# Waiting for the last six stores on the sync engine instead of on GpSimd

## The chip, the cores and the metric

The kernel runs on one core of a Trainium2 chip. The metric is the device time of one execution in microseconds, from the start of the program to its end, as the median of repeated runs. The profile of the kernel is one further execution, recorded by the hardware profiler.

A core has five engines, each with its own program: TensorE (PE, whose weight loads are listed as PEld), VectorE (DVE), ScalarE (ACT), GpSimd (POOL) and SyncE (SP). They meet through semaphores. A line "SPq" or "POOLq" in the profile is an instruction that the engine's sequencer handles by itself (a wait, a branch, a DMA issue, a drain).

## The reference, cut to what matters

The reference is one inference step of a small decoder: one RWKV-7 layer and one forgetting-attention layer, each between two half-weighted SwiGLU feed-forward blocks, for 256 prompt tokens and for 8 x 8 new tokens of sequences that have a cache.

```python
h = h + 0.5 * swiglu(rms_norm(h, g0), w_in0, w_out0)
h = h + mixer(rms_norm(h, gm))            # RWKV-7 in layer 0, attention in layer 1
h = h + 0.5 * swiglu(rms_norm(h, g1), w_in1, w_out1)
...
return (y_prompt, y_sample, k_prompt, v_prompt, logf_prompt, wkv_prompt, shift_prompt,
        k_sample, v_sample, logf_sample, wkv_sample, shift_sample)
```

Of the twelve outputs, `y_prompt` (256 x 1024) and `y_sample` (64 x 1024) are the trunk's result and are known last. The other ten (keys, values, forget values, states, shifts) are known far earlier and are stored while the work goes on.

## The kernel before, in words

All 320 tokens (256 + 64) stand side by side in the columns of a feature-major residual `h`, and every weight is brought in by slabs of 1 MB or less. The products are done three times each (lines 722 to 724: high part by high part, high by low, low by high), which makes TensorE the busiest engine. One program is written out per engine: `@block.sync` (line 540) issues nearly all DMAs, `@block.tensor` (705), `@block.scalar` (1555), `@block.vector` (2014) and `@block.gpsimd` (2794).

The end of the kernel goes like this. TensorE finishes the last feed-forward block (`ffn(3)`) and turns `h` back to token-major by 24 transposes (line 1552) into six PSUM banks: three groups of tokens (128, 128 and 64) by two halves of 512 features. VectorE copies banks 0, 2 and 4 (line 2791) and ScalarE banks 1, 3 and 5 (line 2011) to `y_tok` in SBUF. The sync engine waits for each copy in turn and issues one store for it (line 702); each store adds 16 to the semaphore `y_stored` when its data has landed.

GpSimd's program is short. It scales two small weights, masks some operands of the RWKV scan, issues the early stores and, in a loop of 8 times 8 (lines 2869 to 2873), the loads of the cached forget values. Its DMAs go through the queue that the profile calls software_dynamic; those of the sync engine go through hardware_dynamic. After the loop nothing is left for GpSimd but to wait for stores: six kinds that were issued long before, and last `y_stored`.

```python
            pool.wait_ge(S("logf_stored"), 32)
            pool.wait_ge(S("k_stored"), 48)
            pool.wait_ge(S("v_stored"), 48)
            pool.wait_ge(S("y_stored"), 96)
```

Of the kernel before, what the change touches and what calls it, by code (L numbers as in the profile page):

```python
# [250 lines left out]
def build(nc, A, O):  # L251
# [22 lines left out]
    with ExitStack() as ctx:  # L274
# [5 lines left out]
        def S(name):  # L280
            if name not in sems:
                sems[name] = ctx.enter_context(nc.semaphore(name))
            return sems[name]
# [257 lines left out]
        def _(sp):  # L541
# [156 lines left out]
            for i in range(6):  # L698
                t, g, j = first["y"] + i, i % 3, i // 3
                sp.wait_ge(*((act_freed, freed["a"][t + 1]) if i % 2 else (dve_freed, freed["d"][t + 1])))  # L700
                dst = O["y_prompt"][0, g * P:(g + 1) * P] if g < 2 else O["y_sample"].rearrange("b t d -> (b t) d")
                sp.dma_start(dst[:, j * 512:(j + 1) * 512], y_tok[0:P if g < 2 else TS, g, j * 512:(j + 1) * 512]
                             ).then_inc(S("y_stored"), 16)

        @block.tensor
        def _(pe):
# [849 lines left out]
        def _(act):  # L1556
# [43 lines left out]
            def ffn(n):  # L1600
# [3 lines left out]
                def ups(i):  # L1604
                    for j in range(4):
                        slot, _, value = slabs[s0 + j + 2]
                        act.wait_ge(S(f"slab{slot}"), i * 16 + value)
                        act.activation(part(s0 + j + 2, 1), raw(s0 + j + 2), ACT.Copy).then_inc(S("w_hi"), 1)  # L1608
                        if i is peeled and j == 0 and n != 2:
                            root_mean(f"ffn{n}")  # L1610
                        for mt in range(2):
                            if j % 2 == 0:
                                act.wait_ge(dve_freed, i * 8 + (d0 + 2 * j + mt + 1))
                                act.activation(sg[:, j + mt, :], sg[:, j + mt, :], ACT.Silu  # L1614
                                               ).then_inc(S("silu_ready"), 1)
                            else:
                                act.wait_ge(dve_freed, i * 8 + (d0 + 2 * j + mt + 1))
                                f = 2 * (j // 2) + mt
                                act.activation(hid_hi[:, bass.ds(i * 4 + f, 1), :], hid[:, bass.ds(i * 4 + f, 1), :],  # L1619
                                               ACT.Copy).then_inc(S("hid_hi"), 1)  # L1620
# [1174 lines left out]
        def _(pool):  # L2795
# [83 lines left out]
            pool.wait_ge(S("logf_stored"), 32)  # L2879
            pool.wait_ge(S("k_stored"), 48)  # L2880
            pool.wait_ge(S("v_stored"), 48)
            pool.wait_ge(S("y_stored"), 96)

def param_rows(inputs):
# [34 lines left out]
```

## Time and profile before

| | |
|---|---|
| median of 3 runs | 1607.17 us |
| lowest and highest run | 1606.51 and 1610.16 us |
| span of the profiled execution | 1605.8 us |
| median of the runs less that span | 1.4 us |
| PE busy | 1562.1 us (97%) |
| DVE, ACT busy | 974.1 us (61%), 688.6 us (43%) |
| POOL busy | 94.3 us (6%) |

The span goes from the first to the last instruction of the kernel. For the profiled execution no other time than its span is recorded, so what lies around the span (start and end of the program outside the kernel's instructions) is taken as the difference to the median, 1.4 us. "Busy" counts the work of the engines; waits, branches and drains are not in it, and the chain of waits on the page ends at the last piece of such work too.

### The profile page before, as it was taken

The numbers are of one execution on the slowest core, as the hardware profiler recorded it, in microseconds if no ns is written. First come the engines' busy times: TensorE is split into PE (matmuls) and PEld (weight loads), VectorE is DVE, ScalarE is ACT, GpSimd is POOL, SyncE is SP. The second block draws the span as 40 slices with busy tenths as digits, with TensorE's granted clock in tenths as the row PEclk, the third lists the DMA queues.
The fourth block names the chain that finished last, engine by engine and source line by source line (L and its number), as shares of the span: only waits on it lengthen the run. The fifth ranks groups of instructions, "written<-read, shape, count | busy, mean of one in ns | idle before, by whom it ended". The sixth has DMA issues, their size and how long they took to land.

```text
span 1605.8 us, 34794 instructions
## 1 busy us (share of the span) xinstructions
PE 1562.1 (97%) x14400; PEld 1470.5 (92%) x14400; DVE 974.1 (61%) x1539; ACT 688.6 (43%) x1048; POOL 94.3 (6%) x129
## 2 busy tenths in 40 slices
PE   7999999998999999999999999999999999999997
PEld 7999997997888899999999999999777769999997
DVE  6655436686886575554467655546767766655532
ACT  5443325564656544433343443333445544433321
POOL 0000000002322100000002430000000000000000
PEclk9999999999999999999999999999999999999999
DMA  7444452430100554444545544447689984444441
GB/s 234 157 155 139 141 180 68 153 109 16 30 17 18 165 170 157 145 137 154 163 128 181 164 151 142 144 153 256 232 308 385 387 289 132 140 149 157 142 154 53
DMA packets 207199, 255.02 MB, mean 159 GB/s; under 512 B 17858, under 2 KB 188114, under 8 KB 206946
## 3 DMA queue, kind: packets, MB, share of 16 engines
q1 hardware_dynamic: 203426, 247.64, 46.0%
q0 software_dynamic: 3648, 5.57, 1.4%
q8 instruction: 96, 1.57, 0.4%
q14 instruction: 29, 0.24, 0.0%
HBM read 246.84 MB, written 6.35 MB: 158 GB/s over the span
## 4 chain that ended last, share of the span: by engine, by line
PE 89%; DVE 7%; ACT 2%; issue 1%; DMA 1%; SPq 0%; DVEq 0%
PE ps L722 23%; PE ps L723 23%; PE ps L724 23%; PE ps L1017 4%; PE ps L1012 3%; PE ps L1358 3%; PE ps L1447 2%; PE ps L774 1%; DVE ring_r L2034 1%; DVE arena L2183 1%; PE ps L1442 1%; PE ps L1152 1%; PE ps L1168 1%; PE ps L1043 1%; PE ps L1374 0%
## 5 line engine op out<-in xcount | busy, mean ns | idle before, releaser
L722 PE MATMUL ps<-arena_r,ring_r 128*128 128x320 f32 (+1 forms) x2016 | 625.8, 310 | 0.0
L724 PE MATMUL ps<-arena_r,ring_r 128*128 128x320 f32 (+1 forms) x2016 | 623.3, 309 | 0.0
L2034 DVE TENSOR_TENSOR ring_r<-ring,ring_r 128x2048 fp32r<-128x2048 f32 (+1 forms) x130 | 291.3, 2242 | 254.2 <-ACT ring_r L1564 148.4
L722 PEld LDWEIGHTS ps<-arena_r,ring_r 128*128 128x128 f32 x2016 | 379.8, 188 | 3.9 <-issue 3.0
L724 PEld LDWEIGHTS ps<-arena_r,ring_r 128*128 128x128 f32 x2016 | 379.8, 188 | 0.0
L723 PE MATMUL ps<-arena_r,ring_r 128*128 128x320 f32 x1136 | 351.0, 309 | 0.0
L723 PE MATMUL ps<-xn_r,ring_r 128*128 128x320 f32 (+2 forms) x880 | 272.3, 309 | 0.0
L723 PEld LDWEIGHTS ps<-arena_r,ring_r 128*128 128x128 f32 x1136 | 213.2, 188 | 0.2
L2034 DVE TENSOR_TENSOR arena_r<-arena,arena_r (+3 forms) x155 | 141.5, 923 | 109.8 <-ACT arena_r L1564 49.1
L1564 ACT ACTIVATE ring_r<-ring 128x2048 fp32r<-128x2048 f32 (+1 forms) x70 | 128.3, 1834 | 130.0 <-DMA ring<-in_ffn_w_out 90.3
L722 PE MATMUL ps<-arena_r 128*128 128x320 f32 x592 | 183.2, 309 | 0.0
L724 PE MATMUL ps<-arena_r 128*128 128x320 f32 x592 | 182.9, 309 | 0.0
L723 PEld LDWEIGHTS ps<-xn_r,ring_r 128*128 128x128 f32 x880 | 166.7, 189 | 0.2
L1608 ACT ACTIVATE ring_r<-ring 128x2048 fp32r<-128x2048 f32 x60 | 114.0, 1900 | 8.6 <-DMA out_k_sample<-arena 8.3
L1619 ACT ACTIVATE arena_r<-arena (+1 forms) x80 | 37.1, 472 | 174.9 <-DVE arena L2109 174.9
L722 PEld LDWEIGHTS ps<-arena_r 128*128 128x128 f32 x592 | 111.1, 188 | 0.1
L724 PEld LDWEIGHTS ps<-arena_r 128*128 128x128 f32 x592 | 111.1, 188 | 0.0
L1614 ACT ACTIVATE arena<-arena 128x320 f32<-128x320 f32 x80 | 36.6, 472 | 146.1 <-DVE arena L2098 146.0
L723 PE MATMUL ps<-arena_r 128*128 128x320 f32 x304 | 93.9, 309 | 0.0
L723 PE MATMUL ps<-xn_r,arena_r 128*128 128x320 f32 x288 | 89.0, 309 | 0.0
L1358 PE MATMUL ps<-const,ring 128*128 128x128 f32 x512 | 67.1, 277 | 0.3 <-ACT arena L1915 0.3
L1358 PEld LDWEIGHTS ps<-const,ring 128*128 128x128 f32 x512 | 55.9, 140 | 11.6 <-issue 10.4
(365 smaller groups left out, 1877.9 us busy)
## 6 DMA issues: line engine op xcount, KB each, us to landing
ring<-in_ffn_w_in SPq DMA_DIRECT2D x67, 1024.0 KB, 5.1
arena<-in_cache_v SPq DMA_DIRECT2D x64, 512.0 KB, 6.5
ring<-in_cache_k SPq DMA_DIRECT2D x64, 512.0 KB, 5.6
ring<-in_ffn_w_out SPq DMA_DIRECT2D x24, 1024.0 KB, 5.2
arena<-in_ffn_w_in SPq DMA_DIRECT2D x21, 1024.0 KB, 5.1
ring<-in_rw_w_rkv SPq DMA_DIRECT2D x11, 1024.0 KB, 5.2
ring<-in_ffn_w_out SPq DMA_DIRECT2D x12, 768.0 KB, 4.3
arena<-in_ffn_w_out SPq DMA_DIRECT2D x8, 1024.0 KB, 5.2
```

Of the source, the lines that this page charges most:

```text
L722: pe.matmul(out, part(s, 1)[:, k, cs], x_hi, start=first_, stop=False)
L723: pe.matmul(out, part(s, 1)[:, k, cs], x_lo, start=False, stop=False)
L724: return pe.matmul(out, part(s, 0)[:, k, cs], x_hi, start=False, stop=last)
L1012: return pe.matmul(out, lhsT, rhs, start=start, stop=stop)
L1017: mm = pe.matmul(out(pr), lhsT(pr), rhs(pr), start=start, stop=stop)
L1358: mm = pe.transpose(ps[:, turn_bank(b, j, half), m * P:(m + 1) * P], k_page(b, j)[:, (4 * half + m) * P:(4 * half + m + 1) * P], ident)
L1447: mm = pe.matmul(ps[32 * g:32 * g + 32, bk, c0:c0 + 256], q_cur[b % 2][:, (2 * g + r) * 32:(2 * g + r + 1) * 32], k_feat[u % 2][:, 2 * g + ...
L1564: act.activation(part(s, 1), raw(s), ACT.Copy).then_inc(S("w_hi"), 1)
L1608: act.activation(part(s0 + j + 2, 1), raw(s0 + j + 2), ACT.Copy).then_inc(S("w_hi"), 1)
L1614: act.activation(sg[:, j + mt, :], sg[:, j + mt, :], ACT.Silu).then_inc(S("silu_ready"), 1)
L1619: act.activation(hid_hi[:, bass.ds(i * 4 + f, 1), :], hid[:, bass.ds(i * 4 + f, 1), :], ACT.Copy).then_inc(S("hid_hi"), 1)
L2034: return TT(out, x, high.bitcast(F32), ALU.subtract)
```

## The change

One line moves. The wait for the six stores of the result goes from the end of GpSimd's program to the end of the sync engine's program, behind the issue of the last of these stores. Semaphore, value and stores stay as they are.

```diff
@@ -701,6 +701,7 @@
                 sp.dma_start(dst[:, j * 512:(j + 1) * 512], y_tok[0:P if g < 2 else TS, g, j * 512:(j + 1) * 512]
                              ).then_inc(S("y_stored"), 16)
+            sp.wait_ge(S("y_stored"), 96)
 
         @block.tensor
         def _(pe):
@@ -2879,7 +2880,6 @@
             pool.wait_ge(S("logf_stored"), 32)
             pool.wait_ge(S("k_stored"), 48)
             pool.wait_ge(S("v_stored"), 48)
-            pool.wait_ge(S("y_stored"), 96)
```

On the sync engine the end of the program, with the six stores of the result, stood like this before:

```order
L702 DMA out_y_prompt<-arena 128x512 [waits dve_freed_bank]
L702 DMA out_y_prompt<-arena 128x512 [waits act_freed_bank]
L702 DMA out_y_sample<-arena 64x512 [waits dve_freed_bank]
L702 DMA out_y_prompt<-arena 128x512 [waits act_freed_bank]
L702 DMA out_y_prompt<-arena 128x512 [waits dve_freed_bank]
L702 DMA out_y_sample<-arena 64x512 [waits act_freed_bank]
L274 UNCONDITIONAL_BRANCH
```

And now:

```order
L702 DMA out_y_prompt<-arena 128x512 [waits dve_freed_bank]
L702 DMA out_y_prompt<-arena 128x512 [waits act_freed_bank]
L702 DMA out_y_sample<-arena 64x512 [waits dve_freed_bank]
L702 DMA out_y_prompt<-arena 128x512 [waits act_freed_bank]
L702 DMA out_y_prompt<-arena 128x512 [waits dve_freed_bank]
L702 DMA out_y_sample<-arena 64x512 [waits act_freed_bank]
L274 UNCONDITIONAL_BRANCH [waits y_stored]
```

The jump to the common end now waits for `y_stored`; no instruction is added on this engine. On GpSimd the end of the program (the last pass of the loop of loads, then the jump to the common end with all the waits gathered on it) stood like this before:

```order
L2871 TENSOR_LOAD pt_sb
L2871 ISA x2
L2873 ISA
L2873 DMA extra<-in_cache_logf 128x16
L2869 REGISTER_ALU
L2869 COMPARE_AND_BRANCH
L274 UNCONDITIONAL_BRANCH [waits logf_stored,state_out2,k_stored,state_out1,v_stored,state_out0,y_stored,wkv_prompt_out,shift_stored]
```

And now, with line numbers one higher:

```order
L2872 TENSOR_LOAD pt_sb
L2872 ISA x2
L2874 ISA
L2874 DMA extra<-in_cache_logf 128x16
L2870 REGISTER_ALU
L2870 COMPARE_AND_BRANCH
L274 UNCONDITIONAL_BRANCH [waits state_out2,logf_stored,state_out1,k_stored,state_out0,v_stored,wkv_prompt_out,shift_stored]
```

`y_stored` is gone from the list; the other eight semaphores are the same.

## Rows read from the trace of the kernel before

**Rows 1.** The page: span, chain of work that ended last.
```profile
span 1605.8 us, 34794 instructions
PE 89%; DVE 7%; ACT 2%; issue 1%; DMA 1%; SPq 0%; DVEq 0%
```

**Rows 2.** Windows at the end: stretch, its length, busy time by engine, PEclk, DMA share, GB/s.
```profile
1590.00:1597.00 7.00, 5.23 (x42) 4.95 (x40) 3.05 (x5) 1.78 (x3) 0.00 (x0) 1.00 0.32 107
1597.00:1599.30 2.30, 0.00 (x0) 0.00 (x0) 0.00 (x0) 0.00 (x0) 0.00 (x0) 1.00 0.67 243
1599.30:1605.80 6.50, 0.00 (x0) 0.00 (x0) 0.00 (x0) 0.00 (x0) 0.00 (x0) 0.57 0.00 0
```

**Rows 3.** Timeline of the end, sync engine: start, duration, engine, line, what.
```profile
1595.97 0.46 SPq L702 DMA_DIRECT2D out_y_prompt<-arena  x1
1596.47 0.49 SPq L702 DMA_DIRECT2D out_y_sample<-arena  x1
```

**Rows 4.** DMA issues: KB each, us from issue to landing.
```profile
out_y_prompt<-arena SPq DMA_DIRECT2D x4, 256.0 KB, 2.5
out_y_sample<-arena SPq DMA_DIRECT2D x2, 128.0 KB, 2.6
```

**Rows 5.** Lines 2881 and 2882, GpSimd's last waits: ns min/median/max, first and last start.
```profile
L2881 POOLq EVENT_SEMAPHORE  x1: 43/43/43, 956.1 to 956.1; - x1
...
L2882 POOLq EVENT_SEMAPHORE  x1: 43/43/43, 1599.2 to 1599.2; - x1
```

**Rows 6.** Line 274, the common end, all engines, same columns.
```profile
L274 POOLq EVENT_SEMAPHORE  x2: 17/17/17, 1605.7 to 1605.7; - x2
L274 PEldq DRAIN  x1: 2042/2042/2042, 1593.2 to 1593.2; - x1
L274 DVEq DRAIN  x1: 730/730/730, 1594.8 to 1594.8; - x1
L274 ACTq DRAIN  x1: 619/619/619, 1595.3 to 1595.3; - x1
L274 SPq DRAIN  x1: 368/368/368, 1597.0 to 1597.0; - x1
L274 POOLq COMPARE_BRANCH  x1: 38/38/38, 1599.3 to 1599.3; - x1
L274 POOLq DRAIN  x1: 6187/6187/6187, 1599.4 to 1599.4; - x1
L274 SPq EVENT_SEMAPHORE  x1: 17/17/17, 1605.8 to 1605.8; - x1
```

**Rows 7.** Line 2906, the program's start: the drains of two engines there.
```profile
L2906 SPq DRAIN  x1: 7/7/7, 0.1 to 0.1; - x1
...
L2906 POOLq DRAIN  x1: 183/183/183, 0.5 to 0.5; - x1
```

**Rows 8.** Line 2873, the last DMAs that GpSimd issues, and their landing.
```profile
L2873 POOL DMA_DIRECT2D extra<-in_cache_logf x64: 535/535/569, 873.4 to 955.8; - x64
...
DMA to landing us min/median/max: 1.8/2.9/4.8
```

**Rows 9.** DMA issues by engine: first and last of GpSimd's, of the sync engine's.
```profile
ring<-in_ffn_w_in SPq DMA_DIRECT2D x67, 1024.0 KB, 5.1
...
ring<-in_state_wkv POOLq DMA_DIRECT2D x8, 256.0 KB, 4.3
...
pt_sb<-in_page_table SPq DMA_DIRECT2D x1, 0.2 KB
...
out_logf_sample<-small POOLq DMA_DIRECT2D x1, 4.0 KB, 3.4
```

## The prediction

> **What bounds the kernel now.** I read the page first. Its chain of waits is TensorE for 89% of the span [rows 1], so nearly all of the 1605.8 us is matmul time, and no edit to a wait at the very end touches that. The chain view follows work, though, and drains and semaphore waits are not work. So I cut the last 16 us into windows. Until 1597.0 engines are busy; from 1597.0 to 1599.3 none is, but the DMA engines are, at 0.67 of their time; from 1599.3 to 1605.8 no engine is busy, the DMA share is 0.00 and nothing is moved [rows 2]. That last stretch of 6.5 us is what this change is about, and the page's chain does not show it.
>
> Next I went through the end in order of time. The sync engine issues the last store of the result at 1596.47 for 0.49 us [rows 3]; a store of that kind lands 2.6 us after its issue [rows 4], so at about 1599.1. GpSimd has been idle in its own program since its last earlier wait at 956.1; its wait for `y_stored` is met at 1599.2 [rows 5], which agrees with the landing to 0.1 us. Then comes the common end [rows 6]: a branch of 38 ns at 1599.3, GpSimd's drain of 6187 ns at 1599.4, and at 1605.7 its two semaphore instructions of 17 ns each, which release the others; they leave at 1605.8. The other four drains had begun between 1593.2 and 1597.0, and the latest of them, that of the sync engine, was over at 1597.0 + 0.4 = 1597.4. So from 1599.4 to 1605.6 the whole core stands still for one instruction, GpSimd's drain, and that drain could not start before the wait in front of it had been met.
>
> **What the change does, step by step.**
>
> On GpSimd it removes one condition. All the others there are met by 956.1, the start of the last wait ahead of `y_stored` [rows 5]: they passed one behind the other without a stop. So the jump to the common end and the drain now come at about 956.2 instead of 1599.4. The loads of forget values that GpSimd issued last began up to 955.8, and the slowest took 4.8 us to land [rows 8]; if the drain waits for them, it begins its own part at about 961 and ends near 967. I take its length as unknown between 0.2 us (its drain at the program's start, with nothing behind it [rows 7]) and some 6.2 + 4.8 = 11 us. In either case 630 us of TensorE work lie beside it, and nothing is queued behind it on GpSimd but the two semaphore instructions of the barrier. Cost on the path: 0. What goes is the whole of the 6.187 us.
>
> On the sync engine the wait is added ahead of the jump. What is queued behind it is that engine's drain and its report to the barrier; no DMA follows, so no transfer starts later. It will be met when GpSimd's was, at 1599.2, since the six stores and what feeds them are not touched. Then the sync engine's jump and drain, which were hidden before, stand on the path. The jump costs what GpSimd's did from its wait to its drain (1599.2 to 1599.4, 0.2 us), and this term was there before. The drain is new on the path. Bounds from rows: 0.007 us (this engine's drain at the start, with nothing issued [rows 7]) and 0.368 us (its drain at the end [rows 6], which came within 0.1 us behind a DMA issue that ended at 1596.96 [rows 3]). After a wait of over two microseconds no issue is under way, so I take a value near the lower end, 0.1 us.
>
> Last comes the hand-over. Before, GpSimd went from its own drain straight into its two semaphore instructions; now it waits in the first of them for the sync engine's report. The release in the other direction shows the price of such a hop: GpSimd's second instruction at 1605.7, the sync engine's answer at 1605.8, so at most 0.1 us [rows 6]; I take 0.05 us, bounds 0 and 0.1.
>
> The sum: 1605.8 - 6.19 + 0.10 + 0.05 = 1599.8 us of span; with the bounds, 1605.8 - 6.19 + 0.01 = 1599.6 to 1605.8 - 6.19 + 0.37 + 0.1 = 1600.1. The span of before lies 1.4 us below the median of the runs; the same distance gives 1601.2, and from the median itself 1607.17 - 6.04 = 1601.1. I predict 1601.1 us, 0.38% below. What ends last then is the landing of the last store and the barrier behind it.
>
> **A rule that speaks against it.** The drain of 6187 ns stands inside the profiled span, and the timed runs are 1.4 us above that span. The Trainium skill ("Runtime: NRT & Kernel Launch", section "The ~15µs preamble/postamble breakdown") says that a profile's total is longer than the time the runtime reports by about 6.2 us, the same for every kernel, for closing the trace. If GpSimd's drain were that, it would fall in the profile alone and the median would stay. The rows do not bear it out: the drain stands ahead of GpSimd's last semaphore instructions, inside the kernel's program, and the timed runs are longer than the profiled span, not shorter by 6.2. It is kept as a rival (the first below), whose time follows from rows.
>
> **The rivals.**
>
> (1) The drain is a matter of the profiled execution: the span falls by 6 us and the timed runs do not. For it: I have no timed row of the drain. Against it: without the drain the kernel's own part in a timed run would be 1605.8 - 6.2 = 1599.6, and 7.6 us would have to lie around it instead of 1.4. Time: 1607.2. Chance 4%.
>
> (2) The drain does not depend on GpSimd's own past but on something that ends only at the end, for instance all stores under way on the core. Then, begun at 956, it lasts until that is over, and its 6.2 us stand behind 1599.2 as before, or the sync engine's drain takes them over. For it: both other drains that I compare with ran with nothing else going on or cost far less, so no row shows a drain of GpSimd behind its DMAs at another time. Against it: at 1599.4 all DMA was over (share 0.00 [rows 2]) and GpSimd's last own load had landed by 955.8 + 4.8 = 960.6 [rows 8], so nothing outstanding is seen that it could have been waiting for; 6.187 us looks like work of its own. Shared by its 84 DMAs (eleven groups, the first and last in [rows 9]) it is 74 ns for each. Time: 1607.2. Chance 5%.
>
> (3) Part of it returns: GpSimd, left in the barrier for 640 us, is slow to answer, or some microseconds of its drain come only with the release. Against it: its wait for `y_stored` was also 643 us long and was met within 0.1 us of the landing [rows 4, 5]. Time: between 1602 and 1606, say 1604. Chance 3%.
>
> (4) The other side, slower: the long drain is the price of standing behind many finished DMAs, and the sync engine pays it too once it drains with all of its own finished. It has issued 326 (33 groups, first and last in [rows 9]), so at GpSimd's 74 ns each its drain would be 326 x 0.074 = 24 us, and the time 1607.17 - 6.1 + 24 = 1625 us. It decides from 6.1 / 326 = 19 ns for one DMA on; slower by over 0.2% from (6.1 + 3.2) / 326 = 29 ns. Against it: before, the sync engine's drain took 0.368 us with at least 320 of the 326 long landed [rows 6], which is 1.1 ns for each. Chance 3%.
>
> **How the numbers follow.** The forecast has 85%, the four rivals 4, 5, 3 and 3%. About 0.2%, 3.2 us, is what a measurement of this kernel can tell from no change. The forecast and half of rival 3 are below 1604.0: faster 0.87. Rivals 1 and 2 and the rest of rival 3: same 0.10. Rival 4: slower 0.03. The forecast's own bounds are 1600.9 to 1601.4; the three runs of before lay from 0.7 below to 3.0 above their median, and the median of other runs can be off by a good part of that. So the range is 1599.9 to 1603.4, which holds nearly all of the forecast's 85% and leaves the rivals outside.
>
> **What would show it right or wrong.** In the profile after: GpSimd's drain near 956 and not behind 1599; the sync engine's wait met at about 1599.2 and its drain behind it, under 0.4 us; GpSimd's two semaphore instructions within 0.2 us of that; a span of about 1599.8; the stretch without busy engines and without DMA down from 6.5 us to about 0.5. TensorE's, VectorE's and ScalarE's busy times and the issue of the stores near 1596.5 must stay. Wrong would be a drain of GpSimd that still ends behind 1599 (rival 2), a sync drain of microseconds (rival 4), a gap between the sync engine's drain and the release (rival 3), or a shorter span with an unchanged median (rival 1).

## The result and the profile after

The changed kernel takes 1599.55 us (median of 9 runs, 1596.93 to 1604.65); the kernel before, in 9 runs, 1606.58 us (1604.32 to 1614.30). The ratio is 0.9956, with a 95% interval of 0.9944 to 0.9968: faster by about 7 us, between 5 and 9. The forecast was 1601.1 us, with a range that ended at 1599.9; the time lies 0.35 us outside it.

The span of the profiled execution is 1600.1 us. First the common end of the program in the profile after (line 274; durations in ns as min/median/max, then the first and last start). It answers to [rows 6].

```profile
L274 POOLq EVENT_SEMAPHORE  x2: 17/17/17, 1599.9 to 1600.0; - x2
L274 POOLq COMPARE_BRANCH  x1: 38/38/38, 956.8 to 956.8; - x1
L274 POOLq DRAIN  x1: 6187/6187/6187, 956.9 to 956.9; - x1
...
L274 SPq COMPARE_BRANCH  x1: 38/38/38, 1599.7 to 1599.7; - x1
L274 SPq DRAIN  x1: 7/7/7, 1599.8 to 1599.8; - x1
L274 SPq EVENT_SEMAPHORE  x1: 17/17/17, 1600.0 to 1600.0; - x1
```

GpSimd's drain has moved from 1599.4 to 956.9 and has kept its length to the nanosecond, 6187 ns, although the last three loads in front of it were still under way (they landed at 957.4, 958.8 and 959.2). The sync engine's jump is met at 1599.7, its drain takes 7 ns (368 before), and GpSimd's two semaphore instructions follow at once. The second view is the waits of the sync engine's queue (total us, times, longest us), in the last 10 us:

```profile
SPq L274 <- DMA out_y_sample<-arena: 2.2, 1, 2.2
...
SPq L274 <- PEq L274: 0.2, 1, 0.2
```

The added wait is 2.2 us for the last store's landing; the wait in the barrier, 8.4 us before, is 0.2 us. The third view is the windows (stretch, length, busy time of PE, PEld, DVE, ACT and POOL, PEclk, DMA share, GB/s), which answer to [rows 2]:

```profile
1590.50:1597.50 7.00, 5.24 (x42) 4.97 (x41) 3.05 (x5) 1.79 (x3) 0.00 (x0) 1.00 0.31 107
1597.50:1599.70 2.20, 0.00 (x0) 0.00 (x0) 0.00 (x0) 0.00 (x0) 0.00 (x0) 1.00 0.71 257
1599.70:1600.10 0.40, 0.00 (x0) 0.00 (x0) 0.00 (x0) 0.00 (x0) 0.00 (x0) 1.00 0.00 0
```

The stretch in which nothing works and nothing moves is 0.4 us long, against 6.5 us in [rows 2]; what stands before it is the same. Around GpSimd's drain in the middle of the kernel TensorE works on without a gap (first row the 7.2 us with the drain in them, then 6.8 us behind it):

```profile
956.00:963.20 7.20, 7.20 (x51) 7.20 (x50) 3.22 (x3) 3.18 (x4) 0.54 (x1) 1.00 0.46 151
963.20:970.00 6.80, 6.80 (x49) 6.80 (x48) 4.87 (x7) 2.21 (x4) 0.00 (x0) 1.00 0.43 145
```

One number reads the change best: the gap between the landing of the result's last store, as the trace has it, and the end of the span. It is 6.688 us before and 0.399 us after, a gain of 6.289 us.

### The profile page after: what moved, and what is told of

Read it like the earlier page. It is cut to its first block, busy times and chain, and to the rows that moved or that the text cites. A ratio compares the mean times of both kernels' runs of the same rounds, so it can differ in the third digit from the quotient of the medians.

```text
span 1600.1 us, 34795 instructions
## 1 busy us (share of the span) xinstructions
PE 1563.8 (98%) x14400; PEld 1472.0 (92%) x14400; DVE 974.6 (61%) x1539; ACT 688.5 (43%) x1048; POOL 95.8 (6%) x129
## 3 DMA queue, kind: packets, MB, share of 16 engines
q0 software_dynamic: 3648, 5.57, 1.4%
q8 instruction: 96, 1.57, 0.4%
## 4 chain that ended last, share of the span: by engine, by line
PE 90%; DVE 6%; ACT 2%; DMA 1%; issue 1%; SPq 0%; DVEq 0%
PE ps L723 23%; PE ps L724 23%; PE ps L725 23%; PE ps L1018 4%; PE ps L1013 3%; PE ps L1359 3%; PE ps L1448 2%; PE ps L775 1%; DVE ring_r L2035 1%; PE ps L1044 1%; PE ps L1443 1%; PE ps L1153 1%; PE ps L1169 1%; PE ps L1108 1%; DMA ring<-in_ffn_w_in 1%
## 5 line engine op out<-in xcount | busy, mean ns | idle before, releaser
L1359 PEld LDWEIGHTS ps<-const,ring 128*128 128x128 f32 x512 | 55.9, 140 | 11.6 <-issue 10.4
```

Source lines behind the costliest of these rows:

```text
L1359: mm = pe.transpose(ps[:, turn_bank(b, j, half), m * P:(m + 1) * P], k_page(b, j)[:, (4 * half + m) * P:(4 * half + m + 1) * P], ident)
```

## The experiments

The explanation to test, called theory D: all of the gain is GpSimd's drain, which stood behind the last wait and now stands beside TensorE's work. Open were two things: why the median lay outside the range, and what the 6187 ns are.

### The spread: the unchanged kernel against itself, the changed one once more

No edit. Both ran on one chip and share 35 runs of the kernel before. A ratio here and below is the one on record; it is not always the quotient of the two medians beside it, and where that matters both are given.

> The unchanged kernel against itself, for the spread. Theory S (the median lay below the range because the time of one execution scatters by several microseconds and three runs do not fix a median): single runs scatter by 4 us or more to both sides, the ratio is 1.000 within 0.002, and a run's time goes with its granted clock, while the piece from the last store's landing to the end stays at 6.7 us. Theory M (the three runs of before gave the time well, and the change saved a further microsecond elsewhere): runs scatter by under 2 us, as the first two of the three did.

> The changed kernel once more, on the same chip as the unchanged one. Theory S: before less after is the 6.0 us worked out at the end of the program, ratio 0.9963, and the interval holds it. Theory M: the change saves about 7 us, ratio 0.9956, and 1 us of it shows in the trace ahead of the last store (its landing earlier than 1599.2 against the same clock).

Measured: the unchanged kernel 1607.73 us (12 runs, 1605.25 to 1611.38) against 1607.86 us for itself (35 runs, 1603.50 to 1615.48), ratio 1.0004 (0.9990 to 1.0018). The changed kernel 1600.70 us (12 runs), ratio 0.9964 (0.9949 to 0.9978; the quotient of the medians is 0.9955). In these 35 runs of before the standard deviation of the span is 2.4 us, and a run's span goes with its granted clock (correlation -0.71). In every one of them the time is 1.57 to 1.68 us more than the span, so the scatter is inside the span. It isn't at its end. GpSimd's part of the common end in the unchanged kernel, then in the changed one:

```profile
L274 POOLq EVENT_SEMAPHORE  x2: 17/17/17, 1603.8 to 1603.9; - x2
L274 POOLq COMPARE_BRANCH  x1: 38/38/38, 1597.5 to 1597.5; - x1
L274 POOLq DRAIN  x1: 6187/6187/6187, 1597.6 to 1597.6; - x1
```

```profile
L274 POOLq EVENT_SEMAPHORE  x2: 17/17/17, 1597.0 to 1597.1; - x2
L274 POOLq COMPARE_BRANCH  x1: 38/38/38, 954.0 to 954.0; - x1
L274 POOLq DRAIN  x1: 6187/6187/6187, 954.1 to 954.1; - x1
```

Both executions end earlier than those profiled first, by 1.8 and 2.9 us, and the gap from the last landing to the end is again 6.688 and 0.399 us. Of theory S the scatter holds: single runs lie 4 us and more to both sides. Its ratio, 0.9963, is 0.0001 from the one on record, but the interval holds the 0.9956 of theory M too, and the medians differ by 7.2 us. So the times do not tell the 6.3 us at the end of the trace from the 7 us of theory M. The traces show no gain ahead of the last store: its landing after, 1599.67 in the first profile and 1596.80 in this one, lies on both sides of 1599.16 before, and it stands 3.31 and 3.29 us behind the end of ScalarE's last copy before, 3.30 and 3.28 us after. Whether some tenths of a microsecond more were gained elsewhere stays open. How much of the scatter the clock makes is not settled by a correlation.

### One part alone: both engines wait

```diff
+            sp.wait_ge(S("y_stored"), 96)
...
             pool.wait_ge(S("v_stored"), 48)
             pool.wait_ge(S("y_stored"), 96)
```

> One part alone: the sync engine waits for the six stores and GpSimd still does too. If the whole gain is GpSimd's drain (theory D), the drain stands behind 1599 again with 6.187 us, and the time is that of before, 1607 (ratio 1.000). If the gain were in where the sync engine stands (rival W: its jump and drain behind a wait are cheaper), the time would be about 1600, ratio 0.996.

Measured: 1607.49 us, ratio 0.9999 (0.9985 to 1.0012). Its common end:

```profile
L274 SPq COMPARE_BRANCH  x1: 38/38/38, 1599.5 to 1599.5; - x1
L274 POOLq COMPARE_BRANCH  x1: 38/38/38, 1599.6 to 1599.6; - x1
L274 SPq DRAIN  x1: 7/7/7, 1599.7 to 1599.7; - x1
L274 POOLq DRAIN  x1: 6187/6187/6187, 1599.8 to 1599.8; - x1
```

The sync engine does here all that it does in the changed kernel, and nothing is gained: its drain is over at 1599.7, and GpSimd's, behind the wait that was left on it, runs until 1606.0. The gain is in taking the wait off GpSimd, not in putting it on the sync engine. Rival W falls.

### The cause alone: no drain on GpSimd

```diff
-        block = ctx.enter_context(nc.Block())
+        block = ctx.enter_context(nc.Block(no_gpsimd_drain=True))
```

> The kernel before with its wait on GpSimd, but without GpSimd's drain at the end of the block; nothing else differs. Theory D: the gap behind the last landing falls from 6.7 to about 0.5 us, time 1600.5, ratio 0.996, the same as the change. Rival E (the drain only happens to stand there, and the last microseconds are a closing of the program that any instruction would show): the gap stays near 6.7 us and the time at 1607.

Measured: 1601.86 us, ratio 0.9970 (0.9955 to 0.9985; the quotient of the medians is 0.9963), which overlaps the interval of the change. Its profile, with the wait still on GpSimd:

```profile
L274 POOLq EVENT_SEMAPHORE  x2: 17/17/17, 1597.0 to 1597.0; - x2
...
L274 SPq DRAIN  x1: 369/369/369, 1594.6 to 1594.6; - x1
L274 POOLq COMPARE_BRANCH  x1: 38/38/38, 1596.8 to 1596.8; - x1
```

The last of these, the sync engine's, is over at 1595.04, ahead of the landing at 1596.68, so it is off the path.) The changed kernel, which keeps the drain and hides it, has a gap that is even 0.07 us shorter.

### What the drain costs: more DMAs and fewer

The kernel before with 84 more DMAs on GpSimd, the changed kernel with the same, and the kernel before with 28 instead of 84. For the first two, the edit behind the loop of loads:

```diff
+            for j in range(84):
+                pool.dma_start(spare[j:j + 1, :], A["page_table"][0:1, 0:4]).then_inc(S("spare_in"), 16)
+            pool.wait_ge(S("spare_in"), 16 * 84)
```

For the third, in place of that loop:

```diff
+            for b in range(BS):
+                pool.dma_start(lfp[:, b, :, :], A["cache_logf"][b * PAGES:(b + 1) * PAGES].rearrange("a t h -> t a h")
+                               ).then_inc(S("lfp_in"), 16)
```

> The kernel before, and GpSimd issues 84 further DMAs of 16 bytes each from the page table to a spare tile, right behind its loop of loads near 956, and waits for them there (168 DMAs instead of 84, nothing reads them). Theory N (the drain costs 74 ns for each DMA that GpSimd has issued): drain 12.4 us, time 1613, ratio 1.004. Rival C (a fixed price of a drain behind any DMA): drain 6.2 us, time 1607, ratio 1.000. Rival P (it goes by packets, of which the loads have more): drain between, 6.3 to 9 us.

> The changed kernel with the same 84 further DMAs of 16 bytes. All theories of the drain: it stands near 1060 with the length of the run above, beside TensorE's work, and the time is that of the changed kernel, about 1600, ratio to before 0.996. Against the run above the two differ by 12 us if theory N holds, by 6 us if rival C does. If a drain of 12 us in the middle of the work disturbed anything, TensorE's busy share around 1060 would fall.

> The kernel before, with the 64 loads of cached forget values made 8 larger ones (28 DMAs instead of 84 on GpSimd); it leaves out the look-up of the page numbers and takes pages in order, so the loads take less of GpSimd's time. Theory N: drain 28 x 74 ns = 2.1 us, time about 1603, ratio 0.9975. Rival C: drain 6.2 us, time 1607, ratio 1.000. Rival P (by packets): a drain near 6 us, since the bytes and rows moved are the same.

Measured: 1607.88 us, ratio 1.0009 (0.9996 to 1.0023); 1599.28 us, ratio 0.9959 (0.9944 to 0.9973); 1603.06 us, ratio 0.9972 (0.9957 to 0.9986). GpSimd's drain in the three, one row each:

```profile
L274 POOLq DRAIN  x1: 6922/6922/6922, 1599.8 to 1599.8; - x1
```

```profile
L274 POOLq DRAIN  x1: 6922/6922/6922, 999.2 to 999.2; - x1
```

```profile
L274 POOLq DRAIN  x1: 1625/1625/1625, 1599.4 to 1599.4; - x1
```

With 28 DMAs the drain is 6.187 - 1.625 = 4.6 us shorter. The time agrees: the ratio's 0.0028 is 4.5 us (its interval 2.2 to 6.9), though the two medians differ by 2.8 us only. So the price goes with what GpSimd has issued, and rival C, a fixed price, falls. Rival P falls as far as it goes by rows and bytes, which are the same. By packets it does not fall, since these are not the same. GpSimd's queue on the page (packets, MB, share), before and with 28 DMAs:

```profile
q0 software_dynamic: 3648, 5.57, 1.4%
```

```profile
q0 software_dynamic: 1856, 5.56, 1.3%
```

That is (3648 - 1856) / 56 = 32 packets for each DMA that is gone, and the queue has 6336 with 168 DMAs, again 32 for each one added. So a price for a DMA and one for a packet are the same in these runs.

But 168 DMAs made the drain 6.9 us, not the 12.4 us of theory N. In the changed kernel a drain of either length is hidden: 0.9959 with 168 DMAs, 0.9956 and 0.9964 with 84. It stands at 999.2 there and not near 1060 as expected, since the added DMAs are issued every 0.5 us, and TensorE is busy in all of the 7.0 us beside it.

### Is a small DMA cheaper, or is there a limit?

The kernel with 28 DMAs, and 56 or 24 of the 16-byte ones added by the edit above; then the kernel before with 126 of them added.

> GpSimd's drain so far: 28 DMAs 1.625 us, 84 DMAs 6.187 us, 168 DMAs (84 of them of 16 bytes) 6.922 us. Here 28 as in the run with fewer DMAs, and 56 of 16 bytes: 84 again. It leaves out the look-up of the page numbers. Theory L (each DMA costs 81 ns, the same for a small one, up to a limit of some 93 that are still looked at): drain 6.2 us. Rival T (the small ones cost 9 ns each, there is no limit): drain 1.625 + 56 x 0.009 = 2.1 us.

> 28 DMAs as in the run with fewer, and 24 of 16 bytes: 52. It leaves out the look-up of the page numbers. Theory L: drain 1.625 + 24 x 0.0815 = 3.6 us. Rival T: 1.625 + 24 x 0.009 = 1.8 us. A drain that is neither means that the cost isn't a line in the count.

> The kernel before with 126 further DMAs of 16 bytes on GpSimd, 210 in all. So far the drain took 1.625 us for 28, 3.576 for 52, 6.187 for 84: 81.4 ns for each beyond the eighth. For 168 it took 6.922 instead of 13.0. If there is a limit to what a drain looks at (theory L), 210 give 6.9 us again. If the line only bends (rival B: 8.75 ns for each beyond the 84th), they give 6.187 + 126 x 0.00875 = 7.3 us.

One execution each, since the question is the drain's length alone. The three drains:

```profile
L274 POOLq DRAIN  x1: 6189/6189/6189, 1600.1 to 1600.1; - x1
```

```profile
L274 POOLq DRAIN  x1: 3576/3576/3576, 1598.8 to 1598.8; - x1
```

```profile
L274 POOLq DRAIN  x1: 10352/10352/10352, 1598.3 to 1598.3; - x1
```

The first two settle the size: 28 + 56 DMAs cost what the 84 of before cost, though the look-up of the page numbers is left out here, and 28 + 24 lie on the line between, at 81.4 ns for each DMA (1.625, 3.576 and 6.187 us for 28, 52 and 84). Rival T falls, and a DMA of 16 bytes is as dear as one of 8 KB. Each of the added ones is again 32 packets (2624 on the queue with 52 DMAs, 7680 with 210), so the price may as well be 2.5 ns for a packet: no run has a DMA of another number of packets added or left out. The third takes the limit away: 210 DMAs give 10.4 us, neither 6.9 (theory L) nor 7.3 (rival B). From 168 to 210 the slope is again 3.430 / 42 = 81.7 ns. So there is one price for a further DMA, and two numbers of DMAs that are not charged: 6.187 / 0.0815 = 76 are charged of 84 (and 20 of 28, 44 of 52: always all but 8), but only 85 of 168 and 127 of 210. Between 84 and 168 some 75 more drop out of the count. In both of these runs the charged ones are the added ones and one more (85 for 84 added, 127 for 126), as if nearly all in front of them had dropped out. Which ones, and what drops them, is open; no issue of a DMA in that stretch is longer than the others (497 to 532 ns for the 84 added ones), so no time for it was seen there.

### Can it be beaten: stores issued by ScalarE

```diff
                 act.activation(y_tok[0:n, g, j * 512:(j + 1) * 512], bank(t, 512, n), ACT.Copy).then_inc(act_freed, 1)
+                if i > 1:
+                    self_store[0](act, i)
```

> Can it be beaten: the changed kernel, with two of the six stores of the result (those of ScalarE's second and third copy) issued by ScalarE itself instead of the sync engine. The trace has the sync engine issuing the last three stores one behind the other from 1595.9 to 1597.5, the last copy being over at 1596.4. Theory: the last store is issued at about 1596.4, 0.5 us earlier, and the span ends 0.5 us earlier against the last transpose; the time falls by 0.03%, which the median can't show. Rival: ScalarE's issue costs more than the queue that it avoids (its drain, or a landing that stays the same because the DMA engines are what is full), and nothing or some tenths are lost.

Measured: 1599.82 us, ratio 0.9959 (0.9944 to 0.9974), which is that of the changed kernel. The issues, the landing, and the sync engine's jump in its profile:

```profile
L703 SPq DMA_DIRECT2D out_y_prompt<-arena x3: 360/397/432, 1591.8 to 1593.4; - x3
L703 SPq DMA_DIRECT2D out_y_sample<-arena x1: 542/542/542, 1592.6 to 1592.6; - x1
L703 ACTq DMA_DIRECT2D out_y_prompt<-arena x1: 383/383/383, 1592.9 to 1592.9; - x1
L703 ACTq DMA_DIRECT2D out_y_sample<-arena x1: 547/547/547, 1593.9 to 1593.9; - x1
...
DMA to landing us min/median/max: 2.0/3.1/3.5
```

```profile
L274 SPq COMPARE_BRANCH  x1: 38/38/38, 1597.5 to 1597.5; - x1
```

From the first issue to the jump it is 1597.5 - 1591.8 = 5.7 us; in the changed kernel 1599.7 - 1594.4 = 5.3 us. The last store is issued 2.2 us behind the first instead of 2.6, as expected, but lands 3.5 us after its issue instead of 2.7. The rival is right: nothing is gained, and the trace loses 0.4 us. While all six were being moved the DMA engines moved up to 405 and 410 GB/s in the two kernels, so it is likely that they, not the queue, set the end; that was not tried by itself. No version beat the changed kernel.

## Why the prediction was right or wrong

**The mechanism held.** GpSimd's drain was the 6.19 us, it went to 956.9 and lies beside TensorE's work; the sync engine's wait was met at the landing; the same stretch without work is 0.4 us instead of the 0.5 forecast. Waiting on both engines gave nothing and leaving out the drain gave the same, which shows the cause of these 6.3 us by its removal.

**The step that failed is the last one, the range around the base.** The sum was taken from a median of three runs, 1607.17 us, and its lower end was set 1.2 us below the forecast, from the 0.7 us by which the lowest of the three lay under that median. The runs show that this is far too little: single runs have a standard deviation of 2.4 us, and the median of before itself was 1606.58, 1607.86 and 1605.88 us in three groups of 9, 35 and 27 runs (the last two on two chips, so the chip may be part of it). Two medians enter the difference of forecast and result; by an estimate from the 2.4 us, one of three runs is uncertain by about 1.7 us and one of nine by 1.0. The 3.2 us that the prediction itself names as what a measurement can tell from no change is wider than its margin of 1.2 us. With such a margin it was luck whether the time fell a few tenths inside or outside. Of the 1.55 us between 1601.1 and 1599.55, 0.6 is the base (1607.17 to 1606.58), 0.25 the sum (next), and 0.7 is left, which no run explains; it is well inside the 1.9 us that the interval of the ratio leaves to either side. Against the base of its own runs the forecast of -6.04 us is a ratio of 0.9962, inside both intervals.

**Terms of the sum that were mis-sized.** The change was put at -6.04 us; the traces have -6.289. Three terms make the difference. The sync engine's drain was taken as 0.10 us and is 0.007, the lower bound: 0.09 us. Its way from the wait to the drain was carried over from GpSimd's, which is 0.240 us in the trace before, but is 0.162, since its jump holds the wait itself while GpSimd had a wait of 43 ns and then a jump: 0.08 us. The hand-over was added as 0.05 us, though GpSimd had needed 0.049 us from its own drain to its first semaphore instruction before, too, and now needs 0.025 from the sync engine's: 0.07 us. The distance between span and time was taken as 1.4 us and is 1.6 to 1.7 in each run of the two kernels for which both are recorded; it did not enter the 1601.1.

**The drain's own price** was guessed as 74 ns for each of 84 DMAs. It is 81.4 ns for each of those that are charged, and 76 of them are, if the price is one for a DMA. The bound of 11 us for the drain at 956 (its own length and the landing of loads in front of it) was not needed: it took 6187 ns there too.

**The rivals.** (1), that the drain is a matter of the profiled execution alone, falls: the timed runs fell as the span did. The Trainium skill ("Runtime: NRT & Kernel Launch", section "The ~15µs preamble/postamble breakdown") names a gap of about 6.2 us by which a profile's total is longer than the reported time. Had the drain been that gap, the timed runs would not have fallen; the time of a run here is 1.6 us above its span. (2), a drain that waits for the end, falls with its start at 956.9 and its equal length. (3), a late return from the barrier: GpSimd answered within 0.1 us after 640 us in it. (4), the slower side: the sync engine's drain behind 326 finished DMAs is 7 ns. The Trainium skill ("DMA: Bandwidth & Descriptors", section "SWDGE vs HWDGE vs iDMA") says that software on GpSimd writes the descriptors of its DMAs into rings, and that for the sync engine's hardware makes them. The two drains, 81.4 ns for each further DMA and 7 ns behind all 326, agree with such a difference; that GpSimd's drain spends its time on these rings is not shown by any run here.

## What to carry to other kernels

Look behind the last work: the chain of waits ends there, and a drain of some microseconds can stand between the last landing and the end without being busy time of anything. The last wait of a program belongs on an engine whose drain is cheap: here the sync engine, with 7 ns, and not GpSimd, with 6.2 us. An engine whose drain is long should have its last wait met early, so that the drain lies beside other work; GpSimd's also got shorter with fewer DMAs (1.6 us for 28). And before a range is drawn around a forecast of 0.4%, the spread of single runs has to be known: three runs don't show it.

## What the runs showed of the hardware that was not expected

GpSimd's drain grows by 81.4 ns with each further DMA of 32 packets, whether of 16 bytes or 8 KB: 1.625 us for 28, 3.576 for 52, 6.187 for 84. It is as long 0.1 us behind the last issue as 640 us behind it, and for one number of DMAs it repeats within 2 ns. Between 84 and 168 DMAs some 75 drop out of the count (6.922 us for 168, 10.352 for 210). The sync engine's drain behind 326 DMAs takes 0.007 us when it comes two microseconds after the last issue, and 0.368 us right behind one.
